# A hybrid decoder layer on eight cores: equal 410-column pieces for all input products, and a new order of the last layer-norm tiles

## The edit

The short set-up path of sets 0 and 1 (halo job and 512-column jobs) goes away, so that all eight sets use the five pairs of 410 columns, and the convolution's list of pieces that it reads follows suit. In the layer norm the reciprocal and the scaling of tile t-1 are now added ahead of tile t's residual for every tile, not for tile 14 alone; the centred gain of tile 14 comes after the first half of tile 15's residual; the first squares of tile 15 come before the scaling of tile 14; and tile 14 is shifted and stored in two halves.

```diff
--- before.py
+++ after.py
@@ -552,7 +552,6 @@
 
         def hc_jobs(cc):
             u, ch, ci = ("hc", cc), chS[cc % NCH], cc % NCH
-            fifths = cc >= 2
 
             def piece(i):
                 c0, n = 410 * i, 410
@@ -570,27 +569,7 @@
                 S.add("dve", lambda e: e.tensor_tensor(out=ch[:, c0:c0 + n], in0=ps[b][:, 0:n], in1=hS[i % 2][:, 0:n], op=ALU.mult),
                       reads=[("hS", i % 2)], writes=[("chS", ci, HD[i])], banks=[b])
 
-            if fifths:
-                return [job(6.4, f, i) for i in range(5) for f in (h_fifth, c_fifth)]
-
-            def halo_job():
-                b = cmm(u, 0, xP, 2, ["xP"])
-                cmm(u, 128, xP, 2, ["xP"], c0=2, b=b)
-                S.add("act", lambda e: e.activation(out=hS[1][:, 0:2], in_=ps[b][:, 0:2], func=AF.Copy), writes=[("hS", 1)], banks=[b])
-                S.add("dve", lambda e: e.tensor_tensor(out=ch[:, 0:2], in0=ps[b][:, 2:4], in1=hS[1][:, 0:2], op=ALU.mult),
-                      reads=[("hS", 1)], writes=[("chS", ci, 0)], banks=[b])
-
-            def h_job(w):
-                b = cmm(u, 0, xO[:, w, :, :], 512, [("xO", w)])
-                S.add("act", lambda e: e.activation(out=hS[w % 2][:, :], in_=ps[b][:, :], func=AF.Copy), writes=[("hS", w % 2)], banks=[b])
-
-            def c_job(w):
-                b = cmm(u, 128, xO[:, w, :, :], 512, [("xO", w)])
-                d0, i = HD[1 + w], w % 2
-                S.add("dve", lambda e: e.tensor_tensor(out=ch[:, d0:d0 + 512], in0=ps[b][:, :], in1=hS[i][:, :], op=ALU.mult),
-                      reads=[("hS", i)], writes=[("chS", ci, d0)], banks=[b])
-
-            return [job(1.0, halo_job)] + [job(8.0, f, w) for w in range(4) for f in (h_job, c_job)]
+            return [job(6.4, f, i) for i in range(5) for f in (h_fifth, c_fifth)]
 
         def sb_jobs(cc):
             u, ch, ci = ("gb", cc), chS[cc % NCH], cc % NCH
@@ -601,8 +580,6 @@
                 b = cmm(u, 0, xO[:, w, :, :], 512, [("xO", w)])
                 S.add("act", lambda e: e.activation(out=sg[i][:, :], in_=ps[b][:, :], func=AF.Silu), writes=[("sg", i)], banks=[b])
                 cr, ac = [("chS", ci, HD[j]) for j in range(5) if 410 * j < d0 + 512 and 410 * j + 410 > d0 - 2], [("acc", i)]
-                if cc < 2:
-                    cr = [("chS", ci, d0), ("chS", ci, HD[w])]
                 S.add("act", lambda e: e.activation(out=acc[i][:, :], in_=ch[:, d0:d0 + 512], func=AF.Copy, scale=w2),
                       reads=cr + ["cst"], writes=ac)
                 for (o, wt) in ((1, w1), (2, w0)):
@@ -940,9 +917,12 @@
             io, i6 = t % NOB, t % 6
             S.add("act", lambda e: e.activation(out=ob[io][:, :], in_=ob[io][:, :], func=AF.Copy, scale=sd[i6][:, 2:3]),
                   reads=halves("ob", io, 0, DM) + [("sd", i6, 2)], writes=halves("ob", io, 0, DM))
-            S.add("pool", lambda e: e.tensor_tensor(out=ob[io][:, :], in0=ob[io][:, :], in1=gb[:, DM:2 * DM], op=ALU.add),
-                  reads=halves("ob", io, 0, DM) + ["gb"], writes=halves("ob", io, 0, DM))
-            store(t, 0, DM)
+            n = 512 if t == last - 1 else DM
+            for c0 in range(0, DM, n):
+                S.add("pool", lambda e, c0=c0: e.tensor_tensor(out=ob[io][:, c0:c0 + n], in0=ob[io][:, c0:c0 + n],
+                                                               in1=gb[:, DM + c0:DM + c0 + n], op=ALU.add),
+                      reads=halves("ob", io, c0, n) + ["gb"], writes=halves("ob", io, c0, n))
+                store(t, c0, n)
 
         def scaled_out(t, c0, n):
             io, i6 = t % NOB, t % 6
@@ -953,7 +933,7 @@
 
         last = TOK // 128 - 1
         for t in range(last):
-            if t == last - 1:
+            if t >= 1:
                 inverse(t - 1)
                 scale_shift_out(t - 1)
             for hf in range(2):
@@ -963,19 +943,18 @@
                 load_xt(t + NXT)
             centre(t)
             spread(t)
-            if 1 <= t < last - 1:
-                inverse(t - 1)
-                scale_shift_out(t - 1)
-            centred_gain(t, 0, DM)
+            if t < last - 1:
+                centred_gain(t, 0, DM)
 
         t, i6 = last, last % 6
         d, a = sd[i6], sa[i6]
         project(t, 0)
         project(t, 1)
         residual(t, 0, 512, 0)
+        centred_gain(t - 1, 0, DM)
         inverse(t - 1)
+        squares(t, 0, 512, 0)
         scale_shift_out(t - 1)
-        squares(t, 0, 512, 0)
         residual(t, 512, 512, 1)
         squares(t, 512, 512, 1)
         small(t, 4, d[:, 0:1], d[:, 1:2], ALU.add, -1.0 / DM, ALU.mult, [("sd", i6, 0), ("sd", i6, 1)])
```

## The computation

```python
def hybrid_layer(x, w_in, conv_w, w_conv_out, w_att_out, b_gate, w_o, ln_g, ln_b):
    proj = jnp.einsum('bsd,de->bse', x, w_in)             # 1024 -> 10752 columns
    q, k, v, g_att, h_c, b_c, c_c, g_conv, gate_logits = jnp.split(proj, idx, axis=-1)
    # mixer B: dilated sliding-window attention, 3 groups of 8 heads
    ...
    y_att = jnp.einsum('bse,ed->bsd', att * jax.nn.silu(g_att), w_att_out)
    # mixer A: short gated convolution, 3 taps, causal
    conv = causal_short_conv(c_c * h_c, conv_w)
    y_conv = jnp.einsum('bse,ed->bsd', (b_c * conv) * jax.nn.silu(g_conv), w_conv_out)
    # gated merge and output projection
    g_c, g_a = jnp.split(jax.nn.sigmoid(gate_logits + b_gate), 2, axis=-1)
    out = jnp.einsum('bsd,de->bse', g_c * y_conv + g_a * y_att, w_o)
    return layer_norm(DN_ALPHA * x + out, ln_g, ln_b)     # over 1024 features
```

## The kernel as it stood

| what | us |
|---|---|
| device time of two of the runs; median of all | 925.59, 926.95; 926.95 |
| profiled execution, its own time | 925.24 |
| its span, slowest core | 923.3 (cores 922.2 to 923.3) |
| TensorE busy / VectorE / ScalarE / GpSimd | 898.1 / 477.0 / 349.4 / 74.3 |
| 128x410 matmuls from 486 to 520 us | 20.8 for 118 |
| full-tile residuals begin at | 895.92, 899.38, 902.83, 906.28 |
| the last multiply of the layer norm (L949, two halves) begins at | 916.79 |

### Profiler output for the unedited kernel

One profiled execution on the slowest core, in us unless ns is written; L12 is line 12 of the kernel. 1 busy time (PEld: TensorE's weight loads), 2 busy tenths in 40 slices (PEclk: granted clock), 3 DMA queues, 4 the chain that ended last, 5 costly groups with the idle time before them and its releaser, 6 DMA issues.

```text
span 923.3 us, 15598 instructions; the slowest of 8 cores (922.2 to 923.3 us)
## 1 busy us (share of the span) xinstructions
PE 898.1 (97%) x5904; PEld 508.3 (55%) x5904; DVE 477.0 (52%) x686; ACT 349.4 (38%) x514; POOL 74.3 (8%) x86
## 2 busy tenths in 40 slices
PE   3999999999999999999999999999999999999995
PEld 2786765558585876555545554445444444444442
DVE  4233446745474545845685455554733333333676
ACT  0103348642535235657442222222322222222575
POOL 5000000000000000000000000000000000000266
PEclk9999999999999999999999999999999999999998
DMA  9996112111200212111222212212295122200284
GB/s 127 158 166 99 24 24 35 24 24 24 46 13 1 46 24 35 25 23 26 45 46 46 35 35 46 37 27 41 35 223 138 30 36 37 40 1 1 106 284 181
DMA packets 21673, 55.82 MB, mean 60 GB/s; under 512 B 1760, under 2 KB 9952, under 8 KB 21216
## 3 DMA queue, kind: packets, MB, share of 16 engines
q0 software_dynamic: 16560, 36.97, 25.2%
q1 hardware_dynamic: 4752, 17.33, 5.4%
q10 hardware_dynamic: 288, 0.52, 0.1%
HBM read 83.39 MB, written 8.39 MB: 99 GB/s over the span
## 4 chain that ended last, share of the span: by engine, by line
PE 95%; DMA 2%; DVE 1%; issue 1%; ACT 1%; POOL 0%; DVEq 0%; ACTq 0%; POOLq 0%
PE pp L435 88%; PE pp L684 5%; PE pp L656 3%; DMA wr<-ws 2%; DVE ys L891 0%; ACT PT L662 0%; POOL xC L399 0%; DVE PT L671 0%; DVE ob L929 0%; ACT junk L908 0%; DVE sd L898 0%; DVE ob L949 0%; POOL wr L346 0%; DVEq L104 0%; DVEq L119 0%
## 5 line engine op out<-in xcount | busy, mean ns | idle before, releaser
L435 PE MATMUL pp<-xC,wr 128*128 128x512 bf16 (+2 forms) x2560 | 539.0, 368 | 0.5 <-DMA wr<-ws 0.5
L435 PEld LDWEIGHTS pp<-xC,wr 128*128 128x128 bf16 x2560 | 245.4, 98 | 273.5 <-issue 3.9
L662 ACT ACTIVATE PT<-pp 128x1024 bf16<-128x1024 f32 x96 | 93.0, 1021 | 105.7 <-PE pp L656 91.1
L435 PE MATMUL pp<-wr,xC 128*128 128x256 bf16 x768 | 87.8, 275 | 13.8 <-DMA xC<-xo 13.8
L480 DVE CAST V<-pp 128x512 bf16<-128x512 f32 (+1 forms) x74 | 48.3, 654 | 86.6 <-PE pp L435 86.3
L435 PEld LDWEIGHTS pp<-wr,xC 128*128 128x128 bf16 x768 | 81.2, 119 | 19.5 <-issue 14.1
L346 POOL DMA_DIRECT2D wr<-ws x54 | 29.0, 537 | 746.9 <-PE pp L435 552.1
L864 DVE TENSOR_TENSOR mS<-pp,gcS 128x512 f32<-128x512 f32 x32 | 22.1, 692 | 117.3 <-PE pp L435 117.3
L671 DVE TENSOR_TENSOR PT<-PT,mk_bf 128x1024 bf16<-128x1024 bf16 x96 | 65.4, 690 | 21.7 <-ACT PT L662 19.3
L500 ACT ACTIVATE KT<-pp 128x512 bf16<-128x512 f32 x72 | 41.4, 580 | 79.4 <-PE pp L435 79.4
L857 ACT ACTIVATE gcS<-pp,cst_sb 128x512 f32<-128x512 f32 x32 | 22.0, 687 | 112.3 <-PE pp L435 112.3
(11 more groups left out here) (60 smaller groups left out, 665.5 us busy)
## 6 DMA issues: line engine op xcount, KB each, us to landing
wr<-ws POOLq DMA_DIRECT2D x42, 512.0 KB, 6.2
xt<-xtok SPq DMA_DIRECT2D x16, 512.0 KB, 6.1
out<-ob SPq DMA_DIRECT2D x15, 512.0 KB, 3.2
xH<-xh POOLq DMA_DIRECT2D x4, 1024.0 KB, 56.2
wr<-ws POOLq DMA_DIRECT2D x8, 384.0 KB, 6.1
xC<-xo POOLq DMA_DIRECT2D x4, 512.0 KB, 17.4
xC<-xo POOLq DMA_DIRECT2D x2, 1024.0 KB, 32.4
wo<-wo POOLq DMA_DIRECT2D x2, 1024.0 KB, 20.1
```

The lines of the kernel that those rows point to most:

```text
L435: inst = e.matmul(ps[bank][:, c0:c0 + n], lhs[k], rhs[k], start=(k == 0), stop=(k == len(lhs) - 1))
L662: S.add("act", lambda e: e.activation(out=PT[h][:, :], in_=pp[h][:, :], func=AF.Exp), writes=[("PT", h)], banks=[2 * h, 2 * h + 1])
```

## Timing with the edit

New time over old: 1.0022, so close to no change.

The changed kernel took 927.78 us (median of 17 runs) against 925.58 us before (17 runs): a ratio of 1.0022, 95% interval 1.0015 to 1.0029. A few runs took 4 to 20% longer, with a lower granted clock on some cores; they are left out of the ratios and of every median and range that follows, and without them the two kernels took 927.74 and 925.56 us. The changed kernel is slower by 2.2 us, within 2%, and above the range that was given. The profiled execution took 928.06 us, with spans of 924.5 to 926.1 us on the eight cores at a granted clock of 0.996 on all of them.

What follows compares the result with a forecast made beforehand. The prediction took TensorE to bound the kernel nearly everywhere (busy 97% of the span). Gains of 0.6 us in the input products and 0.8 us in the tail, 1.4 us off some 926.2 us, gave about 924.8 us, range 923.4 to 926.5.

Steps and rivals of the forecast that it cites:

- Sets 0 and 1 in 410-column pieces: Input products of sets 0 and 1: each set falls from 14.4 to 14.1 us, 0.6 us gained together.
- The lag on VectorE: Layer norm loop: reciprocals ahead of residuals may put VectorE behind 0.05 us a tile, 0.7 us in all, part reaching the end.
- The tail: Last layer norm tiles and their stores: net gain of 0.2 to 1.2 us, say 0.8 us.
- Half of tile 14: Store of tile 14 near the end: one half is on its way some 1.2 us before the rest.
- GpSimd was free for it: Layer norm's end: tile 13's scaling comes a tile earlier, so GpSimd is free for tile 14; no separate size.
- The second half of tile 15's residual: Last tile on VectorE: moving tile 14's gain (1.28 us) ahead of this half delays it by 0.2 us.
- the shorter DMA queue: Stores at the end: last bytes wait for about 256 KB less, 0.65 us, up to 1.4 us if tile 14 is out.
- The prediction's own way to a slower kernel: Layer norm and softmax step: reciprocal's wait couples VectorE and ScalarE in 15 tiles, whole lag lasts, chunks stall TensorE; 927.5 us.

## Review

### Why the prediction was wrong

The prediction said 924.8 us, and the kernel took 927.8 us. The main cause of the loss is the new order in the layer norm's loop, which puts the reciprocal of each tile, and with it a wait for ScalarE, in front of the next tile's residual on VectorE. With that order alone put back the kernel took 925.03 us, 2.7 us less. The sum also started too high, at 926.2 us from two runs, where the kernel before took 925.6 us: a gain of 1.4 us was forecast and a loss of 2.2 us measured, and the high start hides 0.6 us of the miss.

- **Sets 0 and 1 in 410-column pieces: right.** The prediction gave 0.6 us for sixteen two-column matmuls and a slightly dearer split a set. The four chunks of the attention step went from 28.84 to 28.16 us, and with the pieces alone the kernel took 924.64 us against 925.38 us (ratio 0.9992, interval 0.9982 to 1.0001).
- **The lag on VectorE: the term that failed.** The prediction read one tile (3.48 us from residual to reciprocal's end, against 3.45 us a tile on TensorE), took 0.05 us a tile, 0.7 us in all, and let only part of it reach the end, without giving a reason. In the trace tile 0's residual and tile 14's were 47.98 us apart before and 51.13 us after: 3.15 us, and all of it reached tile 14. Three things make up the difference.
  - *The first tile is not like the others.* Its root needs a table load of 1.28 us, and ScalarE spent another 0.6 us on a string of waits ahead of its first squares. Before, the second residual came 3.04 us after the first and the load ran beside it; with the reciprocal in front it came after 5.38 us, so 2.34 us were lost at once: 1.28 for the load, 0.61 for the waits, 0.45 for the rest of the round trip (3.49 against 3.04).
  - *Nothing makes a delay up.* The new loop needs 3.49 us a tile and TensorE 3.45, so each delay stays to the end, whole. TensorE itself stood still for only 0.6 us: it worked ahead of the late residuals, so its idle time does not show the loss. The kernel before, with only the first reciprocal moved forward, had the same 5.38 us in front of its second residual, closed the gap at 2.8 us a tile and took 925.96 us, 0.58 us more than before.
  - *Small delays add up too.* The pitch, the time from one residual to the next, costs 0.46 us from tile 1 to tile 14, and one step of 3.85 us in place of 3.49 adds 0.35 us. Before, the same step took 3.80 us, and the next only 3.11 us. The 0.46 us is what the prediction's 0.05 us a tile was about; by itself that was not far off.
- **The table load is the largest piece, not the whole.** With the changed order kept and one root of a constant taken ahead of the first tile, the load lay in idle time and the string of waits was gone too, tile 14's residual came 49.24 us after tile 0's, and the kernel took 925.96 us: 1.8 us better, still 0.9 us above the kernel with the old loop. That rest is the coupling.
- **The tail: reordered as forecast, and over-priced.** The prediction put 0.8 us on it (0.2 to 1.2), with the lag already taken off. From tile 14's residual to the end of the span the trace shows 0.4 us less, 13.1 for 13.5 us: 0.30 us up to the last multiply (6.71 for 7.01 us) and 0.1 us behind it (6.4 for 6.5). Half of tile 14 did leave early, and GpSimd was free for it; the prediction put that down to tile 13's scaling, but this stood ahead of tile 14's residual already; it is tile 12's that moved. The second half of tile 15's residual was to come 0.2 us later for the moved gain; it came 3.42 us after tile 14's residual, where it had been 3.60. The prediction priced the shorter DMA queue as if the end followed the last byte; why less queueing took only 0.1 us off the end is open. Nor does a run show the tail with GpSimd free and TensorE setting the pace: with the old loop put back GpSimd ran tiles 12 to 14 one behind the other again, and the same tail was 0.15 us longer than the old one.

The prediction's own way to a slower kernel (the two engines coupled in all tiles, the lag reaching the last tile whole, and new chunks that stall TensorE in the attention step, 927.5 us) came within 0.3 us of the time. Its first two parts are what happened; the third is not, for all chunks took 7.04 us. That its number fits is in part luck: it stood 1.3 us above the sum's start, where 2.2 us were measured, and it had nothing for the first tile, the largest piece.

The pieces of the trace add up: 3.15 us lost to tile 14, 0.4 us won behind it and 0.68 us in the attention step leave 2.1 us, beside 2.2 us measured. (In the one profile of the changed kernel half of the 0.68 us is hidden, because the attention step begins 0.35 us later on average over the cores than in the profile before; no run shows why, and single profiles differ that much.)

The Trainium skill, "ScalarE: Activation LUTs", section "What ACT_TABLE_LOAD costs", gives about 1.28 us for the load and about 1.38 us of drain on top for each change of table set. The trace agrees on the load (1.28 us), and not on the rest: the squares ended at 865.27 us and the root began at 866.63 us, 1.36 us in all.

### What to carry to other kernels

In a loop over tiles with several engines, ask of each in-order queue which instruction waits for another engine and what stands behind it. Moving a wait in front of the instruction that frees the bound engine's buffers closes a round trip, and where that round trip is as long as the bound engine's pitch (here 3.49 us against 3.45), every delay stays to the end. Price the first tile by its own rows, not by a tile of the steady state: one-time costs such as a table load are hidden only as long as nothing in front of the critical instruction waits for them, and one early call of the function in idle time takes them off the path.

### What was not expected of the hardware

- ScalarE took from 863.32 to 864.02 us, 0.70 us, to get from the end of VectorE's small instruction to its first squares, through a string of short waits and one stretch of 0.32 us that the profile calls "issue". With one instruction already done on ScalarE beforehand, the same way took 0.09 us (862.60 to 862.69).
- The step from the seventh to the eighth residual was longer in the kernel before (3.80 us), in the changed one (3.85) and in two of the four variants, on every core, and not in the variants with the pieces alone and with the loop put back (3.45 to 3.46). Where the loop through ScalarE sets the pace the profile names "issue" for it (0.36 us); in the kernel before, and in the one with only the first reciprocal moved, it puts the same time down to a wait for TensorE and the next step makes it up. Its cause is open.
